# One pair of score passes for the last local tile and the compressed keys in a sparse-attention and linear-recurrence block

## The chip, the cores and the metric

The kernel runs on all eight cores of one Trainium2 chip, each core on its own share of the tokens, with no exchange between them. The metric is the device time in microseconds of the slowest core. Before the change it was 373.14 us, the median of 3 runs (372.55 to 374.6).

## The reference

A transformer block on 1024 tokens of width 1024, in float32. Two mixers read the same normalised projection. One is a sparse attention with 8 query heads in 2 key groups (4 heads each), head width 64. The other is a gated linear recurrence with 4 heads of width 128. Their outputs are joined, multiplied by `w_out` and added to the input; a squared-ReLU MLP of width 4096 follows.

What the change touches is the attention. For each query it makes three softmaxes: over 63 compressed keys, over the selected blocks (here all 16 blocks are chosen, so all keys up to the query), and over a window of 512 local keys:

```
s = jnp.einsum('bghqd,bgnd->bghqn', qb, kc).astype(jnp.float32) * scale
p_cmp = masked_softmax(s, cmp_end[None, :] <= t[:, None])
o_cmp = jnp.einsum('bghqn,bgnd->bghqd', p_cmp.astype(dtype), vc)
...
return (gb[..., 0:1] * o_cmp + gb[..., 1:2] * o_slc + gb[..., 2:3] * o_win).astype(dtype)
```

The compressed keys are made from windows of 32 tokens, 16 apart, through a small two-layer network; the kernel pads their number to 64 (`NCP`).

## The kernel before

Each core computes 128 output rows (`P`) and reads the 1024 tokens up to its own last one, in 8 tiles of 128. The engines run hand-written streams that are tied by semaphores. The order of the middle part is one list, `SCHEDULE`, built by `schedule()` (line 152): every engine walks it and does its own part of each entry. It weaves the attention with "units", which are 512-column projection products of 24 matmuls (line 1492) that only fill TensorE's time, and with the chores of the recurrence (gates, tree levels, state).

Attention goes in 16 rounds (`ROUNDS`), two per head. Round r starts with TensorE's `scores(r)` (line 1500): in an even round the queries of the head times all 1024 keys, in an odd round times the 640 local keys and the 64 compressed ones. VectorE adds the mask and takes the maximum (line 1145), ScalarE makes the exponentials (line 943), TensorE transposes them (`probs_T`, line 1533), ScalarE and VectorE copy them out, and TensorE multiplies them by the values (`values`, line 1549). The order on TensorE around the change is: second half of the transposes of round r-1, `scores(r)`, 5 fill matmuls, `values(r-1)`, 10 fill matmuls, first half of the transposes of round r.

Queries are kept as a high part and a low part (`QT_H`, `QT_L`), so each score product is a pair of passes, lines 1508 and 1509. The two have different stationary operands, and each of them has its own weight load. The keys of group g lie in `KT[g]`: 64 rows with the high part of the keys, and in the other 64 rows the low part; the compressed keys lie in a tile of their own, `kcT`. They are written once, at the stage `compressed` (about 100 us into the span): ScalarE copies both groups out of PSUM in one instruction, VectorE then subtracts to get the low parts.

After the attention, the same weave ends with the output projection (line 1389) and the MLP, whose 64 weight tiles of 512 KB stream in by DMA. Each is split by ScalarE into a high part (line 772) and by VectorE into a low part (line 544), and TensorE waits for the low part. In the last stage the tiles are called `v_raw`, `v_high`, `v_low`, and a `v_raw` buffer is loaded again once the low part of what it held is made.

Of the kernel before, what the change touches and what calls it, by code (L numbers as in the profile page):

```python
# [3 lines left out]
F32 = mybir.dt.float32  # L4
F32R = mybir.dt.float32r
# [8 lines left out]
P = 128  # L14
S = 1024
D = 1024
NT = S // P
OWN = NT - 1
KC = D // P
NH, NG, DK = 8, 2, 64  # L20
# [3 lines left out]
NCP = NCMP + 1  # L24
CMP_STEPS = CMP_LEN // 2
NW = 512 // P + 1
# [3 lines left out]
BW = 512  # L30
# [295 lines left out]
def program(nc, xT, x_own, w_b, w_main, w_cmp, c_small, c_rope, c_masks, c_tree, out):  # L326
    base = (nc.sbuf_base + 31) // 32 * 32

    def sb(name, shape, dt, at):
        return nc.alloc_sbuf_tensor_at(name, list(shape), dt, offset=base + at)  # L330
# [15 lines left out]
    wl2 = [sb(f"v_low_{i}", [P, 1024], F32R, a) for i, (_, a) in enumerate(split2_at)]  # L346

    at = {"next": RAW1_AT + RAW1 * 4096}

    def take(n):  # L350
        a = at["next"]
        at["next"] += (n + 31) // 32 * 32
        return a

    F_AT, KT_AT, QT_AT = take(16384), take(13312), take(4096)
    R_AT, T_AT, KK_AT = take(4096), take(4096), take(10752)
    V_AT = take(6784)
    PROBS_AT, PT_AT, KDT_AT = take(4096), take(4096), take(4096)
# [9 lines left out]
    f = sb("hgrn_f", [P, HH, S], F32, F_AT)  # L368
# [2 lines left out]
    T = sb("hgrn_suffix", [P, S], F32, T_AT)  # L371
    sqt = sb("head_squares", [P, 1024], F32, T_AT)
    tree = sb("tree_masks", [P, len(LEVELS), P], I32, T_AT)
    KT = [sb(f"kT_{g}", [P, (NT + NW) * P], F32R, KT_AT + 6656 * g) for g in range(NG)]
    QT_H = [sb(f"qT_high_{g}", [P, HPG, P], F32R, QT_AT + 2048 * g) for g in range(NG)]
    QT_L = [sb(f"qT_low_{g}", [P, HPG, P], F32R, (KDT_AT, QROW_AT)[g]) for g in range(NG)]
    probs = sb("probs", [P, S], F32, PROBS_AT)
# [32 lines left out]
    hT_L = sb("hiddenT_low", [P, NFT, P], F32R, R_AT)  # L410

    masks = sb("masks", [P, S + NW * P + NCP], BF16, take(2 * (S + NW * P + NCP)))
    kcT = sb("cmp_kT", [P, NG, NCP], F32R, take(4 * NG * NCP))
    vcx = sb("cmp_v", [P, NG, DK + 1], F32, take(8 * (DK + 1)))
    cst = sb("constants", [P, NCST], F32, take(4 * NCST))
    rt = sb("roots", [P, 4, 64], F32, take(1024))
# [267 lines left out]
    with nc.Block() as block:  # L684
# [86 lines left out]
        def _(act):  # L771
# [87 lines left out]
            for stage, i in SCHEDULE:  # L859
# [66 lines left out]
                elif stage == "compressed":  # L926
                    act.wait_ge(cmp_full, 1)
                    act.wait_ge(pool_set, 5)
                    copy(vcx[0:NCP, :, 0:DK], ps[0:NCP, 6, 2 * P:3 * P].rearrange("p (g d) -> p g d", g=NG)).then_inc(cmp_act, 1)
                    copy(kcT[:, :, :].rearrange("p g n -> p (g n)"), ps[:, 6, 0:NG * NCP]).then_inc(cmp_act, 1)  # L930
                elif stage == "gate_tanh":
                    act.wait_ge(hf_out, 2 * i + 2)
                    act.activation(f[:, i, :], f[:, i, :], ACT.Tanh, scale=0.5).then_inc(f_sig, 1)
# [80 lines left out]
        def _(dve):  # L1014
# [156 lines left out]
            for stage, i in SCHEDULE:  # L1171
# [34 lines left out]
                elif stage == "compressed":  # L1206
                    dve.wait_ge(cmp_act, 2)
                    for g in range(NG):
                        low = group_rows(1 - g)
                        dve.tensor_tensor(kcT[low, g, :], ps[low, 6, g * NCP:(g + 1) * NCP], kcT[low, g, :].bitcast(F32),  # L1210
                                          ALU.subtract).then_inc(cmp_dve, 1)
                elif stage == "gate_f":
                    dve.wait_ge(f_sig, i + 1)
# [171 lines left out]
        def _(pe):  # L1385
# [114 lines left out]
            def scores(r):  # L1500
                h = r // 2
                g, i = divmod(h, HPG)
                if r % (2 * HPG) == 0:
                    pe.wait_ge(q_twice, 2 * g + 2)
                    pe.wait_ge(pre_rest, pre_count("q", g + 1))

                def both_passes(o, keys, cols):
                    nc.tensor.matmul(o, QT_H[g][:, i, :], keys[:, cols], start=True, stop=False, skip_group_check=True)  # L1508
                    return nc.tensor.matmul(o, QT_L[g][:, i, :], keys[:, cols], start=False, stop=True, skip_group_check=True)  # L1509

                if r:
                    pe.wait_ge(exp_done, r)
                else:
                    pe.wait_ge(a_act, by_act(NT))
                    pe.wait_ge(a_dve, by_dve(NT))
                    pe.wait_ge(R_out, 2)
                    pe.wait_ge(cmp_dve, 2)
                c0, spans = (0, (BW, BW)) if r % 2 == 0 else (NT * P, (BW, WIN - BW))
                for b, w in enumerate(spans):
                    ins = both_passes(ps[:, 2 + b, 0:w], KT[g], slice(c0 + b * BW, c0 + b * BW + w))  # L1520
                if r % 2:
                    ins = both_passes(ps[:, 3, WIN - BW:WIN - BW + NCP], kcT[:, g, :], slice(0, NCP))
                ins.then_inc(sc_full, 1)

            def probs_T(r, g):
# [273 lines left out]
```

## Time and profile before

| | |
|---|---|
| median of 3 runs | 373.14 us |
| the profiled execution | 372.5 us |
| its span, core 4 (slowest) | 370.7 us; the eight cores 369.0 to 370.7 us |
| TensorE's granted clock | 1.0 of full speed on average in every core, 0.998 at the lowest |
| VectorE busy | 261.7 us, 71% |
| ScalarE busy | 202.6 us, 55% |
| DMA | 60.67 MB, mean 164 GB/s; some 340 GB/s in the MLP |

The span runs from the first to the last instruction of the core; 1.8 us of the profiled execution lie around it. TensorE has two rows in a profile: PE for matmuls and PEld for weight loads, which overlap the matmuls. A PE record is longer than the engine is held by it, since matmuls are pipelined: what a matmul costs is read from the distance between starts. Idle time of an engine stands in brackets, with what ended it.

### The profile page before, as it was taken

How to read it: one execution, taken by the hardware profiler on the slowest of the kernel's cores; microseconds unless marked ns; L12 is line 12 of the kernel's file. 1: busy time of each engine (PE TensorE's matmuls, PEld its weight loads, DVE VectorE, ACT ScalarE, POOL GpSimd, SP SyncE). 2: the span in 40 equal slices, each digit the busy share in tenths (PEclk: the TensorE clock that was granted, in tenths of full speed). 3: DMA queues.
4: the chain of work that ended last, by engine and by line, in shares of the span. 5: the costliest groups of instructions: out<-in, count | busy, mean ns of one | idle time of the engine just before them, and what ended most of it. 6: DMA issues, size and time to landing. Idle time of an engine off the chain costs nothing.

```text
span 370.7 us, 5295 instructions; the slowest of 8 cores (369.0 to 370.7 us)
## 1 busy us (share of the span) xinstructions
PE 361.1 (97%) x1977; PEld 306.1 (83%) x1977; DVE 261.7 (71%) x478; ACT 202.6 (55%) x299; POOL 4.9 (1%) x17
## 2 busy tenths in 40 slices
PE   7899999999999999999999999999899999999995
PEld 6688888888978888888889888888767888888884
DVE  2699237989958878578665242428899999999872
ACT  4887144764563533264212122147859999997660
POOL 0000000000000000040000000000000000000000
PEclk9999999999999999999999999999999999999999
DMA  7998301224702421025254322238398999999951
GB/s 189 324 328 302 115 1 57 70 102 110 218 14 88 127 72 57 2 88 145 70 149 113 98 87 67 92 113 215 94 249 240 309 339 346 340 316 306 347 194 57
DMA packets 17449, 60.67 MB, mean 164 GB/s; under 512 B 2064, under 2 KB 2320, under 8 KB 17424
## 3 DMA queue, kind: packets, MB, share of 16 engines
q1 hardware_dynamic: 17136, 60.07, 52.3%
q10 hardware_dynamic: 288, 0.26, 0.3%
q8 instruction: 16, 0.26, 0.3%
q14 instruction: 9, 0.07, 0.1%
HBM read 59.80 MB, written 0.52 MB: 163 GB/s over the span
## 4 chain that ended last, share of the span: by engine, by line
PE 91%; DVE 3%; DMA 2%; issue 1%; ACT 1%; SPq 0%; DVEq 0%; ACTq 0%
PE ps L1389 41%; PE ps L1492 27%; PE ps L1549 6%; PE ps L1533 3%; PE ps L1590 2%; DMA w_raw<-w_main 2%; PE ps L1509 2%; PE ps L1627 2%; PE ps L1508 2%; PE ps L1647 2%; PE ps L1575 1%; PE ps L1719 1%; PE ps L1637 1%; DVE v_low L544 1%; DVE ps L1145 1%
## 5 line engine op out<-in xcount | busy, mean ns | idle before, releaser
L544 DVE TENSOR_TENSOR v_low<-v_raw,v_high 128x1024 fp32r<-128x1024 f32 x68 | 80.0, 1219 | 6.2 <-ACT v_high L772 6.0
L772 ACT ACTIVATE v_high<-v_raw 128x1024 fp32r<-128x1024 f32 x68 | 68.4, 1054 | 8.3 <-DMA v_raw<-w_main 8.2
L544 DVE TENSOR_TENSOR w_low<-w_raw,w_high 128x1024 fp32r<-128x1024 f32 (+1 forms) x32 | 36.7, 1163 | 19.4 <-ACT w_high L772 19.4
L943 ACT ACTIVATE probs<-ps,negmax 128x1024 f32<-128x1024 f32 (+2 forms) x24 | 16.9, 739 | 47.4 <-DVE negmax L1145 47.4
L1389 PE MATMUL ps<-w_high,hT_high 128*128 128x512 f32 (+2 forms) x104 | 36.7, 353 | 2.7 <-DVE w_low L544 1.7
L1389 PE MATMUL ps<-w_low,hT_high 128*128 128x512 f32 (+2 forms) x104 | 36.4, 350 | 0.0
L1389 PE MATMUL ps<-w_high,hT_low 128*128 128x512 f32 (+2 forms) x104 | 36.3, 349 | 0.0
L1492 PE MATMUL ps<-w_high,hT_high 128*128 128x512 f32 x88 | 36.2, 411 | 0.0
L1492 PE MATMUL ps<-w_low,hT_high 128*128 128x512 f32 x88 | 35.9, 408 | 0.0
L1492 PE MATMUL ps<-w_high,hT_low 128*128 128x512 f32 x88 | 35.7, 405 | 0.0
L772 ACT ACTIVATE w_high<-w_raw 128x1024 fp32r<-128x1024 f32 (+1 forms) x32 | 31.7, 1009 | 7.3 <-PE ps L1389 4.1
L772 ACT ACTIVATE probs_T<-ps 128x512 f32<-128x512 f32 x16 | 9.6, 599 | 36.6 <-PE ps L1533 36.6
L1549 PEld LDWEIGHTS ps<-v_rows,probs_T 128*128 128x128 f32 x208 | 25.6, 191 | 1.2
L1389 PE MATMUL ps<-v_high,x1T_high 128*128 128x512 f32 x64 | 26.0, 406 | 0.1
L1492 PE MATMUL ps<-hT_low,w_high 128*128 128x512 f32 x64 | 26.0, 406 | 0.0
L1492 PE MATMUL ps<-hT_high,w_high 128*128 128x512 f32 x64 | 25.7, 402 | 0.0
L1492 PE MATMUL ps<-hT_high,w_low 128*128 128x512 f32 x64 | 25.2, 393 | 0.0
L1389 PE MATMUL ps<-v_high,x1T_low 128*128 128x512 f32 x64 | 25.1, 392 | 0.0
L1389 PE MATMUL ps<-v_high,hiddenT_high 128*128 128x512 f32 x64 | 25.0, 391 | 0.0
L1549 PE MATMUL ps<-v_rows,probs_T 128*128 128x65 f32 x208 | 24.9, 271 | 0.0
L1389 PE MATMUL ps<-v_low,x1T_high 128*128 128x512 f32 x64 | 24.9, 390 | 0.0
L1389 PE MATMUL ps<-v_high,hiddenT_low 128*128 128x512 f32 x64 | 24.9, 389 | 0.0
(215 smaller groups left out, 703.3 us busy)
## 6 DMA issues: line engine op xcount, KB each, us to landing
v_raw<-w_main SPq DMA_DIRECT2D x68, 512.0 KB, 11.0
w_raw<-w_main SPq DMA_DIRECT2D x28, 512.0 KB, 4.8
x_raw<-xT SPq DMA_DIRECT2D x7, 512.0 KB, 11.2
w_raw<-w_cmp SPq DMA_DIRECT2D x4, 512.0 KB, 5.9
w_raw<-w_b SPq DMA_DIRECT2D x4, 280.0 KB, 9.5
x<-x_own SPq DMA_DIRECT2D x1, 512.0 KB, 6.9
out<-x SPq DMA_DIRECT2D x2, 256.0 KB, 2.5
tree_masks<-c_tree SPq DMA_DIRECT2D x1, 448.0 KB, 3.3
```

Source lines behind the costliest of these rows:

```text
L544: eng.tensor_tensor(low[:, 0:w], raw[:, 0:w], high[:, 0:w].bitcast(F32), ALU.subtract).then_inc(split_low_done, 1)
L772: copy = lambda o, i: act.activation(o, i, ACT.Copy)
L943: ins = act.activation(probs[:, c:c + w], SCORES[:, c:c + w], ACT.Exp, bias=negmax[:, 2 * i + n:2 * i + n + 1], scale=-1.0)
L1389: ins = nc.tensor.matmul(o, a[i], b[j], start=first and n == 0, stop=last and n == 2, skip_group_check=True)
L1492: ins = nc.tensor.matmul(o, a, b, start=s == 0, stop=s == UNIT_MM - 1, skip_group_check=True)
L1508: nc.tensor.matmul(o, QT_H[g][:, i, :], keys[:, cols], start=True, stop=False, skip_group_check=True)
L1509: return nc.tensor.matmul(o, QT_L[g][:, i, :], keys[:, cols], start=False, stop=True, skip_group_check=True)
L1533: ins = nc.tensor.transpose(ps[0:keys, 4, n * P:(n + 1) * P], probs[:, c:c + keys], eye)
L1549: ins = nc.tensor.matmul(ps[:, 6, o:o + DK + 1], pT[:, n // 4, n % 4 * P:(n % 4 + 1) * P], v, start=n == 0 or tiles[n - 1][3] != which, st ...
L1590: ins = nc.tensor.matmul(ps[:, HID_BANK[kv], 0:NG * CW - 1], raw1[c % RAW1][:, n % 8 * P:(n % 8 + 1) * P], pairs[:, kv, n % 8, :, :].rearr ...
L1627: ins = nc.tensor.matmul(ps[:, 7, h * P:(h + 1) * P], hk[:, h, :], (qf if i == 0 else hq)[:, h, :], start=True, stop=True, skip_group_chec ...
L1647: ins = nc.tensor.matmul(ps[:, 7, cols], kdT[:, i % 2, cols], vs_[:, i % 2, cols], start=i == 0 and h == 0, stop=i == OWN - 1, skip_group_ ...
```

## The change

The tiles `KT[g]` become 64 columns wider, and the compressed keys are written to these columns; `kcT` is gone. Since the compressed keys now lie right behind the local ones, the second pair of passes of an odd round covers 192 columns (128 local and 64 compressed), and the third pair is left out. The scores land at the same columns of PSUM as before. The ScalarE copy that served both groups becomes two copies, one into each `KT[g]`. All that lies behind `KT` in SBUF up to the masks moves by 512 bytes.

```diff
-    F_AT, KT_AT, QT_AT = take(16384), take(13312), take(4096)
+    F_AT, KT_AT, QT_AT = take(16384), take(NG * KT_BYTES), take(4096)
...
-    KT = [sb(f"kT_{g}", [P, (NT + NW) * P], F32R, KT_AT + 6656 * g) for g in range(NG)]
+    KT = [sb(f"kT_{g}", [P, (NT + NW) * P + NCP], F32R, KT_AT + KT_BYTES * g) for g in range(NG)]
+    cmp_cols = slice((NT + NW) * P, (NT + NW) * P + NCP)
...
-    kcT = sb("cmp_kT", [P, NG, NCP], F32R, take(4 * NG * NCP))
...
-                    copy(kcT[:, :, :].rearrange("p g n -> p (g n)"), ps[:, 6, 0:NG * NCP]).then_inc(cmp_act, 1)
+                    for g in range(NG):
+                        ins = copy(KT[g][:, cmp_cols], ps[:, 6, g * NCP:(g + 1) * NCP])
+                    ins.then_inc(cmp_act, 1)
...
-                        dve.tensor_tensor(kcT[low, g, :], ps[low, 6, g * NCP:(g + 1) * NCP], kcT[low, g, :].bitcast(F32),
+                        dve.tensor_tensor(KT[g][low, cmp_cols], ps[low, 6, g * NCP:(g + 1) * NCP], KT[g][low, cmp_cols].bitcast(F32),
                                           ALU.subtract).then_inc(cmp_dve, 1)
...
-                c0, spans = (0, (BW, BW)) if r % 2 == 0 else (NT * P, (BW, WIN - BW))
+                c0, spans = (0, (BW, BW)) if r % 2 == 0 else (NT * P, (BW, WIN + NCP - BW))
                 for b, w in enumerate(spans):
                     ins = both_passes(ps[:, 2 + b, 0:w], KT[g], slice(c0 + b * BW, c0 + b * BW + w))
-                if r % 2:
-                    ins = both_passes(ps[:, 3, WIN - BW:WIN - BW + NCP], kcT[:, g, :], slice(0, NCP))
                 ins.then_inc(sc_full, 1)
```

TensorE in the score passes of round 1, before. The names end in buffer numbers (kT_116 are the keys of group 0), and 128x128 is the size of the moving operand, keys by columns:

```order
L1508 MATMUL ps<-kT_116,qT_high_118 128x512
L1509 MATMUL ps<-kT_116,qT_low_120 128x512
L1508 MATMUL ps<-kT_116,qT_high_118 128x128
L1509 MATMUL ps<-kT_116,qT_low_120 128x128
L1508 MATMUL ps<-cmp_kT,qT_high_118 128x64
L1509 MATMUL ps<-cmp_kT,qT_low_120 128x64
L1492 MATMUL ps<-hT_low,w_high_54 128x512
L1492 MATMUL ps<-hT_high,w_low_61 128x512
```

The same place after the change (the same lines of code are numbered 3 higher):

```order
L1511 MATMUL ps<-kT_116,qT_high_118 128x512
L1512 MATMUL ps<-kT_116,qT_low_120 128x512
L1511 MATMUL ps<-kT_116,qT_high_118 128x192
L1512 MATMUL ps<-kT_116,qT_low_120 128x192
L1495 MATMUL ps<-hT_low,w_high_54 128x512
L1495 MATMUL ps<-hT_high,w_low_61 128x512
```

Four short matmuls became two, and the fill matmuls follow them directly. This holds in each of the 8 odd rounds; nothing else of TensorE's order moves, and neither VectorE, GpSimd nor the DMA queue has a row more or less or a new wait.

ScalarE at the stage `compressed`, before:

```order
L772 ACTIVATE cmp_v<-ps 64x2x64
L772 ACTIVATE cmp_kT<-ps 128x128
L899 ACTIVATE qT_low_120<-constants 64x512
L908 ACTIVATE qT_high_118<-ps,constants 64x512
L772 ACTIVATE qT_high_118<-qT_high_118 64x512
L908 ACTIVATE qT_high_119<-ps,constants 64x512
```

and after:

```order
L773 ACTIVATE cmp_v<-ps 64x2x64
L773 ACTIVATE kT_116<-ps 128x64
L773 ACTIVATE kT_117<-ps 128x64
L900 ACTIVATE qT_low_120<-constants 64x512
L909 ACTIVATE qT_high_118<-ps,constants 64x512
L773 ACTIVATE qT_high_118<-qT_high_118 64x512
L909 ACTIVATE qT_high_119<-ps,constants 64x512
```

One instruction more stands ahead of the copies that make the queries of both groups.

## Rows read from the trace of the kernel before

**Rows 1.** First part of the page: busy time, share of the span, instructions

```profile
PE 361.1 (97%) x1977; PEld 306.1 (83%) x1977; DVE 261.7 (71%) x478; ACT 202.6 (55%) x299; POOL 4.9 (1%) x17
```

**Rows 2.** The page's chain that ended last, by engine

```profile
PE 91%; DVE 3%; DMA 2%; issue 1%; ACT 1%; SPq 0%; DVEq 0%; ACTq 0%
```

**Rows 3.** Waits of PE over the span: total, times, longest, us

```profile
PE ps L1533 <- ACT probs L943: 0.3, 1, 0.3
PE ps L1627 <- DVE hgrn_A L1291: 0.2, 1, 0.2
```

**Rows 4.** Timeline of PE, score passes of round 1: start us, us, operation

```profile
111.05 0.23 PE L1508 MATMUL ps<-kT,qT_high 128*128 128x128 f32 x1
111.11 0.27 PE L1509 MATMUL ps<-kT,qT_low 128*128 128x128 f32 x1
111.22 0.24 PE L1508 MATMUL ps<-cmp_kT,qT_high 128*128 128x64 f32 x1
111.30 0.28 PE L1509 MATMUL ps<-cmp_kT,qT_low 128*128 128x64 f32 x1
111.41 0.47 PE L1492 MATMUL ps<-hT_low,w_high 128*128 128x512 f32 x1
111.73 0.39 PE L1492 MATMUL ps<-hT_high,w_low 128*128 128x512 f32 x1
111.96 0.40 PE L1492 MATMUL ps<-hT_high,w_high 128*128 128x512 f32 x1
```

**Rows 5.** Timeline of PEld (weight loads), the same stretch

```profile
111.05 0.19 PEld L1509 LDWEIGHTS ps<-kT,qT_low 128*128 128x128 f32 x1
...
111.27 0.19 PEld L1509 LDWEIGHTS ps<-cmp_kT,qT_low 128*128 128x128 f32 x1
...
111.50 0.19 PEld L1492 LDWEIGHTS ps<-hT_high,w_low 128*128 128x128 f32 x1
```

**Rows 6.** Timeline of PE, passes of 256 columns at the start of the kernel

```profile
15.10 0.28 PE L1389 MATMUL ps<-w_high,hT_high 128*128 128x256 f32 x1
...
16.55 0.30 PE L1389 MATMUL ps<-w_high,hT_high 128*128 128x280 f32 x1
```

**Rows 7.** Timeline of DVE, ACT and PE around round 9

```profile
177.53 0.43 DVE L1286 TENSOR_TENSOR hgrn_q<-hgrn_q,hgrn_f 128x256 f32<-128x256 f32 x1 [1.69 <-PE ps L1627]
...
179.37 0.81 DVE L1145 CUSTOM_DVE_ANT_0 ps<-ps,masks 128x640 f32<-128x640 f32 x1
...
180.46 1.00 ACT L943 ACTIVATE probs<-ps,negmax 128x640 f32<-128x640 f32 x2 [4.61 <-DVE negmax L1145]
...
182.44 1.23 DVE L544 TENSOR_TENSOR w_low<-w_raw,w_high 128x1024 fp32r<-128x1024 f32 x1 [2.01 <-ACT w_high L772]
...
185.62 1.16 PE L1627 MATMUL ps<-hgrn_q,hgrn_k 128*128 128x128 f32 x8 [0.22 <-DVE hgrn_A L1291]
```

**Rows 8.** Timeline of ACT, DVE and PE from stage compressed to round 0

```profile
100.96 0.27 ACT L772 ACTIVATE cmp_v<-ps 64x128 f32<-64x128 f32 x1 [0.27 <-PE ps L1601]
101.13 0.26 ACT L772 ACTIVATE cmp_kT<-ps 128x128 fp32r<-128x128 f32 x1
101.41 0.63 ACT L899 ACTIVATE qT_low<-constants 64x512 fp32r<-64x512 f32 x1
...
104.94 0.69 DVE L1251 TENSOR_TENSOR hgrn_f<-ps,row_roots 128x512 f32<-128x512 f32 x1
105.78 1.23 DVE L1145 CUSTOM_DVE_ANT_0 ps<-ps,masks 128x1024 f32<-128x1024 f32 x1
```

**Rows 9.** Windows: us; PE, PEld, DVE, ACT, POOL busy; clock; DMA share, GB/s

```profile
300.00:320.00 20.00, 20.00 (x98) 16.55 (x97) 19.02 (x30) 19.10 (x24) 0.00 (x0) 1.00 1.00 346
```

**Rows 10.** Timelines of the last weight tiles, core 4, then core 2

```profile
357.89 4.81 DVE L544 TENSOR_TENSOR v_low<-v_raw,v_high 128x1024 fp32r<-128x1024 f32 x4 [1.66 <-ACT v_high L772]
...
363.29 0.39 PE L1389 MATMUL ps<-v_high,hiddenT_high 128*128 128x512 f32 x1
...
358.31 1.22 DVE L544 TENSOR_TENSOR v_low<-v_raw,v_high 128x1024 fp32r<-128x1024 f32 x1 [0.84 <-ACT v_high L772]
```

More of the change, by code:

```diff
@@ L348, in program @@
     at = {"next": RAW1_AT + RAW1 * 4096}
+    KT_BYTES = 4 * ((NT + NW) * P + NCP)
     def take(n):
```

## The prediction, made before the changed kernel ran

> **What bounds the kernel now.** I read the page's busy times first: TensorE is busy for 97% of the span, no other engine for more than 71% [rows 1]. The chain of waits says the same in another way, 91% of it is TensorE [rows 2]. So a matmul that goes is time that goes, unless TensorE waits somewhere behind it for something that does not come earlier too. The waits of TensorE show where that could be. In the attention there are only two: 0.3 us for the first exponentials and 0.2 us for `hgrn_A`, the merged tree level of the recurrence [rows 3]. Last I looked at the MLP, where the DMA share is 1.00 and ScalarE and VectorE are both busy for some 19 of 20 us, while TensorE is busy for all 20 [rows 9]. There the streams are close to each other, and the question is whether the weights still come in time.
>
> **What a short pass costs.** In round 1 the passes of 128 columns start at 111.05 and 111.11, those of 64 columns at 111.22 and 111.30, the first fill matmul at 111.41 and the second at 111.73 [rows 4]. The starts of short passes are uneven, and the 0.32 us behind the first fill matmul is more than the 0.23 us between the second and the third. The weight loads explain both: one starts at 111.05, the third of the run at 111.27 and the fifth at 111.50, so a load starts every 0.1125 us (0.45 / 4), whether the pass between them has 128 or 64 columns [rows 5]. The loads stay one matmul ahead, and the last one's delay shows up behind the fill matmul. From 111.05 to 111.73 are 0.68 us: four short passes at 0.1125 and one of 512 columns at 0.23. A short pass is thus paid by its weight load, not by its columns.
>
> What does a pass of 192 columns cost? The trace has none, so I bound it. From below it is the 0.1125 us of one load. From above it is a pass of 256 columns: twelve of them lie between 15.10 and 16.55, 0.121 us each [rows 6]. By columns alone, at the 0.23 us of a 512 pass, 192 would stream in 0.086 us, which is hidden under a load of 0.1125. I take 0.1125. An odd round then pays 2 x 0.1125 in place of 4 x 0.1125 and saves 0.225 us, with 0.208 (4 x 0.1125 less 2 x 0.121) as the lower end. The granted clock is 1.00, the 2.4 GHz level [rows 9], and TensorE has no gap here by which it would fall.
>
> The Trainium skill ("TensorE: Matmul & The Clock Gate", section "Back-to-back issue gap") puts the pace of a stream of weight loads and matmuls with 128 columns at about 81 ns, less than the 0.1125 us of the rows; by that figure a round would save 0.16 us and seven rounds 1.1 us. The measured pace decides.
>
> **Where the saving arrives.** There are 8 odd rounds. The question for each is whether TensorE is the one that is waited for behind it. Between round 1 and round 9 TensorE waits for nothing, so the savings of rounds 1, 3, 5 and 7 move everything behind them, the other engines too, since their attention work is released by TensorE.
>
> Round 9 is different. Its score passes stand just behind a tree level. VectorE, which that tree level released at 177.53, has no further need of TensorE until it releases it: it takes the maximum of round 9 at 179.37 without having been idle, ScalarE makes the exponentials from 180.46 and then a weight split, VectorE goes on with that weight's low part at 182.44 (2.01 us idle for ScalarE) and then with its copies and the next merge, and TensorE starts its tree product at 185.62, having waited 0.22 us [rows 7]. The passes that get shorter lie beside this stretch, not on it. TensorE arrives 0.225 us earlier at 185.4 and waits 0.45 us in place of 0.22. Round 9 gives nothing.
>
> Rounds 11, 13 and 15 have no such wait behind them, and give theirs. So 7 x 0.225 = 1.58 us come out of the attention (7 x 0.208 = 1.46 at the lower end; 8 x 0.225 = 1.80 if round 9 gives too).
>
> **The extra copy.** ScalarE's copy of the compressed keys, 128 columns for both groups, holds it for 0.28 us (101.13 to 101.41). A copy of 64 partitions and 128 columns ahead of it holds it for 0.17 [rows 8]. Two copies of 64 columns cost between 2 x 0.14, no more than now, and 2 x 0.28, so the cost is 0 to 0.28 us; I take 0.1. It moves the copies of the queries, with them the low parts on VectorE, then `hgrn_f` (104.94, 0.69 long, ends at 105.63), and then the maximum of round 0 at 105.78. There are 0.15 us of room between the last two [rows 8], and what is over that reaches the 0.3 us wait for the first exponentials [rows 3] and makes it longer. With 0.1 nothing arrives, with 0.28 it is 0.13. I count 0.03. VectorE's subtractions have the same sizes as before, and all that changes for them is the address.
>
> **The MLP.** If everything behind round 15 moves by the same amount, DMA included, nothing changes there. The buffers for the last 54 weight tiles are loaded again when the low part of an older tile is made, and VectorE's first splits of that stage follow from TensorE's last units. So the stream starts earlier by as much as TensorE does, and I cost this at nothing; if the stream stayed where it is, it would cost what the second rival below says. The cover is thin though: the last low part on core 4 is done at 362.70 (357.89 + 4.81) and TensorE wants it at 363.29 [rows 10].
>
> **The sum.** 1.58 - 0.03 = 1.55 us. The profiled execution took 372.5 us, which gives 370.95. That execution lies 0.64 us under the median of 373.14, so against the median the forecast is 371.6 us.
>
> **Rivals.**
>
> *Columns decide, not passes (10%).* If the array's columns were what counts, 128 + 64 and 192 would cost the same, two times 192 columns either way, and the time would stay at 373.1. The rule for isolated matmuls in the Trainium skill (same page and section) says nearly that: columns over 2.4 GHz plus about 2.5 ns, and never under some 25 ns. Against it stand the rows: 384 columns in four short passes take 0.45 us, while 512 columns in one take 0.23 [rows 4]. It would need the wide pass to cost twice a narrow one, which the 256-column passes at 0.121 speak against [rows 6].
>
> *The weight stream does not move (14%).* In the MLP the DMA queues are full [rows 9]. If the end of the stream is set by bandwidth from a point that does not shift with TensorE, the last low part still comes at 362.70, and TensorE, wanting it at 363.29 - 1.55 = 361.74, waits 0.96. The gain shrinks to 0.6 us: 372.5. For it speaks the 1.66 us that VectorE sat idle ahead of the last four tiles, waiting for ScalarE [rows 10]; against it, that buffers and not the calendar release the loads.
>
> *The last tiles come later than before (8%).* Other issue times mix the packets of eight cores in another way. The last low part comes at 359.53 on core 2 and at 362.70 on core 4 [rows 10], a spread of 3.2 us within one execution. Lateness against TensorE counts from 0.59 us on, and from 0.59 + 1.55 = 2.14 us on the kernel gets slower than before. With one spread more (3.2) TensorE waits 2.6 and the time is 373.14 - 1.55 + 2.6 = 374.2. For more than 0.5% it takes 4.0 us.
>
> **Chances and range.** The forecast has 68%, the others 10, 14 and 8. By itself the forecast spans 370.9 to 372.3: the bounds of its terms (1.33 to 1.80 us saved) and about half a microsecond for how medians of this kernel scatter. With the rivals, the range is 370.5 to 373.3. A difference under 0.5%, 1.87 us, can hardly be told from none here. The forecast is a gain of 1.55, just inside. So "same" is likeliest, 0.62. "Faster" has 0.33: about four in ten of the forecast's share, if round 9 gives too or the medians fall that way. "Slower" has 0.05, from the last rival and a bad median.
>
> **What would show it.** PE has 1961 records, 16 fewer. In an odd round the distance from the start of the first 192 pass to the second fill matmul is 0.45 us in place of 0.68; if it is 0.68, columns decide. TensorE's wait for `hgrn_A` is 0.45 us and still one; if it stays 0.2 or goes, round 9 counted. The wait for the first exponentials stays within 0.3 to 0.4. The last score pass of round 15, the first product of the MLP and the last one all come about 1.5 us earlier. The prediction is wrong if TensorE waits for `v_low` in the last ten microseconds, or if the 192 pass takes more than 0.125 us.

## The result, and the profile after the change

Over 22 runs each, the changed kernel takes 372.72 us (median) and the kernel before 373.63 us. The ratio is 0.996 with a 95% interval of 0.9946 to 0.9974, which of 373.63 us is 1.5 us less (1.0 to 2.0). The forecast was 1.55 us less. Both kernels also had executions near 393 us, at a lowered clock; the ratio leaves them out. The two medians lie only 0.91 us apart because the other executions of each kernel fall into two groups, of which the changed kernel has more in the upper one: before, 11 around 373.05 and 6 around 374.44; after, 8 around 371.30 and 10 around 372.83. From group to group the gain is 1.75 and 1.61 us.

In the page of after the busy times and the chain read:

```profile
PE 361.7 (98%) x1961; PEld 306.0 (82%) x1961; DVE 261.4 (70%) x478; ACT 202.4 (55%) x300; POOL 4.9 (1%) x17
PE 91%; DVE 3%; DMA 2%; issue 1%; ACT 1%; SPq 0%; DVEq 0%; ACTq 0%
```

There are 16 matmuls and 16 weight loads fewer and one ScalarE instruction more [rows 1]; the bound is the same [rows 2]. But the profiled execution of after took 372.72 us against 372.5 before, and its span is 370.9 us against 370.7. Read alone, that says that nothing was gained. The next two rows show what hides the gain. They are of after's core 1, timeline of VectorE (start us, duration us):

```profile
107.54 0.69 DVE L1254 TENSOR_TENSOR hgrn_f<-ps,row_roots 128x512 f32<-128x512 f32 x1
108.32 1.23 DVE L1148 CUSTOM_DVE_ANT_0 ps<-ps,masks 128x1024 f32<-128x1024 f32 x1
```

The maximum of round 0 starts at 108.32, where core 4 of before had it at 105.78 [rows 8]. These 2.54 us were lost long before the changed code. Here is what the chain has for the first weight tile that it names, and the window from 10 to 20 us (us; PE, PEld, DVE, ACT, POOL busy; clock; DMA share, GB/s), after, core 1:

```profile
2.10 8.03 DMA w_raw<-w_main
...
10.00:20.00 10.00, 8.15 (x37) 6.59 (x36) 4.63 (x5) 7.01 (x8) 0.00 (x0) 0.83 1.00 320
```

and the same of before, core 4:

```profile
2.11 7.03 DMA w_raw<-w_main
...
10.00:20.00 10.00, 8.47 (x44) 7.30 (x45) 7.12 (x7) 8.10 (x10) 0.00 (x0) 1.00 1.00 324
```

The first tile took 1.0 us longer to land, and in the ten microseconds behind it TensorE was granted 0.83 of its clock on average; from 14 to 16 us it was 0.50, the lower level of 1.2 GHz. The first 198 matmuls behind the tile took 37.16 us in place of 35.61, 1.55 more. Together these make up the 2.54 us. TensorE had gaps ahead of 14 us in both executions. The changed code runs only later, and the start differs from core to core as well: the first score pass starts between 103.6 and 104.7 us in the execution of before and between 104.3 and 107.2 in that of after. The slowest core of all ten executions in the upper group of after had a mean clock of 0.991 to 0.995. So from here on I count from the first score pass. Three pairs of starts, each before and after, divide the rest of the kernel:

| stretch | before, core 4 | after, core 1 | gain |
|---|---|---|---|
| maximum of round 0 to `hgrn_q` (rounds 0 to 8) | 105.78 to 177.53: 71.75 | 108.32 to 179.03: 70.71 | 1.04 |
| `hgrn_q` to the tree product (beside round 9) | 177.53 to 185.62: 8.09 | 179.03 to 187.12: 8.09 | 0.00 |
| tree product to the product of the last weight tile | 185.62 to 363.29: 177.67 | 187.12 to 364.11: 176.99 | 0.68 |

The three gains are 1.72 us. The starts of before are in [rows 7, 8, 10], those of after in the fence above and below. For all eight cores I use one measure, called the **interval** in what follows: from TensorE's first score pass to the start of VectorE's last operation, mean of the eight cores. It is 262.21 us before and 260.58 after, 1.63 us less, and its spread over the cores is 0.24 and 0.15 us.

**The short passes.** After, core 1, round 1, timeline of TensorE's matmuls, then of its weight loads:

```profile
113.36 0.40 PE L1512 MATMUL ps<-kT,qT_low 128*128 128x512 f32 x1
113.60 0.26 PE L1511 MATMUL ps<-kT,qT_high 128*128 128x192 f32 x1
113.69 0.27 PE L1512 MATMUL ps<-kT,qT_low 128*128 128x192 f32 x1
113.80 0.42 PE L1495 MATMUL ps<-hT_low,w_high 128*128 128x512 f32 x1
114.05 0.39 PE L1495 MATMUL ps<-hT_high,w_low 128*128 128x512 f32 x1
...
113.60 0.19 PEld L1512 LDWEIGHTS ps<-kT,qT_low 128*128 128x128 f32 x1
113.71 0.19 PEld L1495 LDWEIGHTS ps<-hT_low,w_high 128*128 128x128 f32 x1
113.82 0.19 PEld L1495 LDWEIGHTS ps<-hT_high,w_low 128*128 128x128 f32 x1
```

From the first 192 pass to the second fill matmul are 0.45 us (113.60 to 114.05), where [rows 4] had 0.68 (111.05 to 111.73). The loads still start every 0.11 us, now with 192 columns between them, as with 128 and 64 before [rows 5].

**Round 9.** After, core 1, VectorE from the tree level on, then TensorE up to the product that waits:

```profile
179.03 0.43 DVE L1289 TENSOR_TENSOR hgrn_q<-hgrn_q,hgrn_f 128x256 f32<-128x256 f32 x1 [1.69 <-PE ps L1628]
...
180.87 0.81 DVE L1148 CUSTOM_DVE_ANT_0 ps<-ps,masks 128x640 f32<-128x640 f32 x1
...
183.94 1.23 DVE L545 TENSOR_TENSOR w_low<-w_raw,w_high 128x1024 fp32r<-128x1024 f32 x1 [2.01 <-ACT w_high L773]
...
186.32 0.39 PE L1495 MATMUL ps<-w_high,hT_high 128*128 128x512 f32 x1
187.12 1.16 PE L1628 MATMUL ps<-hgrn_q,hgrn_k 128*128 128x128 f32 x8 [0.41 <-DVE hgrn_A L1294]
```

Every distance on VectorE is that of [rows 7]: 1.84 us to the maximum of round 9, 4.91 to `w_low`, 8.09 to the product, and the idle times in brackets are 1.69 and 2.01 again. Only TensorE's bracket grew, from 0.22 to 0.41. The waits of TensorE over the span say it once more (total, times, longest, us):

```profile
PE ps L1628 <- DVE hgrn_A L1294: 0.4, 1, 0.4
PE ps L1392 <- DVE v_low L545: 0.4, 2, 0.2
PE ps L1534 <- ACT probs L946: 0.3, 1, 0.3
```

**The copies.** After, core 1, timeline of ScalarE at the stage `compressed`:

```profile
103.50 0.27 ACT L773 ACTIVATE cmp_v<-ps 64x128 f32<-64x128 f32 x1 [0.28 <-PE ps L1602]
103.67 0.32 ACT L773 ACTIVATE kT<-ps 128x64 fp32r<-128x64 f32 x2
104.01 0.63 ACT L900 ACTIVATE qT_low<-constants 64x512 fp32r<-64x512 f32 x1
```

The two copies hold ScalarE for 0.34 us (103.67 to 104.01), the one before for 0.28 [rows 8].

**The end of the weight stream.** After, core 1, VectorE's last low parts and the first TensorE product that needs the last of them:

```profile
359.39 3.75 DVE L545 TENSOR_TENSOR v_low<-v_raw,v_high 128x1024 fp32r<-128x1024 f32 x3 [0.64 <-ACT v_high L773]
...
364.11 0.39 PE L1392 MATMUL ps<-v_high,hiddenT_high 128*128 128x512 f32 x1
```

The last low part is done at 363.14 and wanted at 364.11: 0.97 us of room, where [rows 10] had 0.59. These two cores alone mislead, though. The room of the eight cores is 0.59 to 3.73 us before (mean 2.51) and 0.09 to 1.91 after (mean 1.17); the smallest is core 7's, where the low part is done at 362.02, the product starts at 362.11 and the one behind it 0.305 us later in place of 0.227. Whether the change or the execution took that room is answered below, by experiments that gain as much. The `v_low` waits of the list above are two, and both lie near 270 us, in the output projection.

**Round by round.** A round's length is the distance between the starts of two rounds' first score passes, mean of eight cores, read from the timelines:

```
round      0    1    2    3    4    5    6    7     8     9    10    11   12   13   14
before  5.87 8.21 8.01 8.21 8.00 8.21 8.00 8.21 10.29 10.89 11.11 11.34 9.34 9.55 9.35
after   5.87 7.97 7.96 7.97 7.96 7.99 7.96 7.99 10.35 10.90 11.11 11.12 9.34 9.33 9.35
gain     .00  .24  .05  .24  .04  .22  .04  .22  -.06  -.01   .00   .22  .00  .22  .00
```

They add up to 1.43 us at the start of round 15; the passes of round 15 itself bring it to 1.65, and 1.63 are left at the last operation of VectorE. The even rounds 2, 4 and 6 gain 0.13 together, which no step of the prediction has.

**Round 8.** It loses 0.06 us, and that is a wait that no list shows. TensorE's first tree product of the recurrence needs `hgrn_q_plain`, a copy of ScalarE. Before, core 4, then after, core 1:

```profile
172.96 0.39 PE L1492 MATMUL ps<-w_low,hT_high 128*128 128x512 f32 x1
...
174.40 0.39 PE L1495 MATMUL ps<-w_low,hT_high 128*128 128x512 f32 x1
174.67 0.57 PE L1628 MATMUL ps<-hgrn_q_plain,hgrn_k 128*128 128x128 f32 x3
...
173.99 0.58 ACT L773 ACTIVATE hgrn_q_plain<-ps 128x512 f32<-128x512 f32 x1
```

Before, the product started at 173.18, 0.227 us behind the fill ahead of it (mean of eight cores), so it did not wait; after, it starts 0.280 behind it. In both it starts 0.10 us behind the end of ScalarE's copy and 4.47 behind the start of VectorE's maximum of round 8. VectorE and ScalarE thus set the pace here too, and TensorE, which had no room before, now comes 0.05 us too early. The brackets count from the modelled end of a matmul (0.39 us for one that holds the engine for 0.23), so a wait this short stays hidden; it shows in the distance between starts.

### The profile page after: what moved, and what is told of

Read it like the earlier page. It is cut to its first block, busy times and chain, and to the rows that moved or that the text cites. A ratio compares the mean times of both kernels' runs of the same rounds, so it can differ in the third digit from the quotient of the medians.

```text
span 370.9 us, 5264 instructions; the slowest of 8 cores (368.1 to 370.9 us)
## 1 busy us (share of the span) xinstructions
PE 361.7 (98%) x1961; PEld 306.0 (82%) x1961; DVE 261.4 (70%) x478; ACT 202.4 (55%) x300; POOL 4.9 (1%) x17
## 4 chain that ended last, share of the span: by engine, by line
PE 91%; DVE 3%; DMA 2%; issue 1%; ACT 1%; SPq 0%; DVEq 0%; ACTq 0%
PE ps L1392 41%; PE ps L1495 27%; PE ps L1550 6%; PE ps L1534 3%; DMA w_raw<-w_main 2%; PE ps L1591 2%; PE ps L1628 2%; PE ps L1648 2%; PE ps L1512 2%; PE ps L1511 2%; PE ps L1576 1%; PE ps L1720 1%; PE ps L1638 1%; DVE v_low L545 1%; DVE ps L1148 1%
## 5 line engine op out<-in xcount | busy, mean ns | idle before, releaser
L1392 PE MATMUL ps<-w_high,hT_low 128*128 128x512 f32 (+2 forms) x104 | 37.1, 356 | 0.0
L1392 PEld LDWEIGHTS ps<-w_high,hT_high 128*128 128x128 f32 x104 | 20.0, 193 | 6.4 <-DVE w_low L545 2.3
```

What stands on the lines that cost most here:

```text
L1392: ins = nc.tensor.matmul(o, a[i], b[j], start=first and n == 0, stop=last and n == 2, skip_group_check=True)
```

## The experiments

The theory: a score pass of up to about 256 columns costs its weight load; 0.22 us come from each odd round but round 9, where VectorE's wait for ScalarE sets the pace; the rest of the kernel follows TensorE. The rivals: columns decide; the new layout in SBUF gives or takes something by itself; the extra copy costs; the end of the weight stream does not move.

From the kernel with 512 columns on, the experiments ran on other chips, where TensorE was granted 0.81 of its clock in much of the MLP; the kernel before took 385 to 390 us there. For them I compare the marks up to round 15, where the clock is 1.00; the rows that show it stand further below. Where no number of executions is given, a kernel ran once.

### The layout without the joined passes

The joined tile and the two copies stay; the third pair of passes comes back.

```diff
-(BW, WIN + NCP - BW)
+(BW, WIN - BW)
...
+                if r % 2:
+                    ins = both_passes(ps[:, 3, WIN - BW:WIN - BW + NCP], KT[g], cmp_cols)
```

> The compressed keys lie behind the local keys and ScalarE makes two copies, as after the change, but the odd rounds keep their third pair: passes of 128 and of 64 columns, read from the joined tile. Measure for this and the other looks: the time from the start of the first score pass (round 0) to the start of VectorE's last operation, mean over the eight cores; it leaves the uneven start of the kernel out and is 262.21 us before and 260.58 us after the change. My theory (a short pass is paid by its weight load, the layout is free): 262.2, as before. Rival (part of the gain comes from the layout, from where the tiles lie): 261.9 or less. Rival (the extra ScalarE copy costs on the path, hidden in the sum): 262.3 or more. Wait for hgrn_A 0.2 us.

Measured: 373.06 us, interval 262.22 (before 262.21); every mark of the 16 rounds lies within 0.02 us of the kernel before. TensorE in round 1, core 0:

```profile
112.00 0.23 PE L1511 MATMUL ps<-kT,qT_high 128*128 128x128 f32 x1
112.06 0.27 PE L1512 MATMUL ps<-kT,qT_low 128*128 128x128 f32 x1
112.17 0.24 PE L1511 MATMUL ps<-kT,qT_high 128*128 128x64 f32 x1
112.25 0.28 PE L1512 MATMUL ps<-kT,qT_low 128*128 128x64 f32 x1
112.36 0.47 PE L1495 MATMUL ps<-hT_low,w_high 128*128 128x512 f32 x1
112.68 0.39 PE L1495 MATMUL ps<-hT_high,w_low 128*128 128x512 f32 x1
```

It is [rows 4] again, 0.68 us from 112.00 to 112.68. The 512 bytes by which the tiles move, the addresses of the compressed keys and the second copy are worth nothing. All of the gain comes with the joined passes.

### Round 9 alone, and all odd rounds but round 9

The same edit, once with `r != 9` and once with `r == 9` as the condition of the third pair.

> Only round 9 has the joined pass of 192 columns, the other seven odd rounds keep passes of 128 and 64. Theory (what round 9 saves is lost in the wait for the tree merge): from first score pass to last VectorE operation 262.2 us, as before, and the wait for hgrn_A 0.4 in place of 0.2. Rival (each of the eight rounds gives a little less, 0.20): 262.0.

> All odd rounds but round 9 have the joined pass. Theory: from first score pass to last VectorE operation 260.6 us, as after the change, with the wait for hgrn_A back at 0.2. Rival (each of eight rounds gives 0.20): 260.8.

Measured for round 9 alone: 372.37 us, interval 262.25. Its waits of TensorE, core 2:

```profile
PE ps L1630 <- DVE hgrn_A L1294: 0.4, 1, 0.4
```

Measured for the other seven: 370.61 us, interval 260.55, and on core 7:

```profile
PE ps L1630 <- DVE hgrn_A L1294: 0.2, 1, 0.2
```

With one round changed nothing is gained and the wait grows; with that round left out everything is gained (260.55 against 260.58) and the wait is as before. What round 9 saves is waited away some 7 us later: shown from both sides.

The kernel in which all odd rounds but round 9 are changed also tells of the end of the weight stream, as it gains what the change gains. Its last low part has 0.82 to 3.30 us of room over the eight cores, 2.30 on average. The layout alone, which gains nothing, has 1.54 to 2.91, 2.33 on average. So the gain does not eat the room, and the 1.17 of after's profiled execution is scatter between executions.

### The second pair 256 columns wide

The pair takes the last 256 columns of the joined tile, so the odd rounds score some keys twice and get other probabilities.

```diff
-                c0, spans = (0, (BW, BW)) if r % 2 == 0 else (NT * P, (BW, WIN + NCP - BW))
+                c0, spans = (0, (BW, BW)) if r % 2 == 0 else (NT * P, (BW, 256))
                 for b, w in enumerate(spans):
-                    ins = both_passes(ps[:, 2 + b, 0:w], KT[g], slice(c0 + b * BW, c0 + b * BW + w))
+                    end = c0 + b * BW + w if r % 2 == 0 or b == 0 else (NT + NW) * P + NCP
+                    ins = both_passes(ps[:, 2 + b, 0:w], KT[g], slice(end - w, end))
```

> The second pair of an odd round has 256 columns in place of 192; it reads the last 256 columns of the joined tile, so the odd rounds score other keys than the reference's and their softmaxes differ; the work of the other engines keeps its size. It measures what 64 more columns cost. Theory (a pass costs the larger of its load, 0.1125 us, and its columns, 0.444 ns each): 256 columns cost 0.114 to 0.121, two of them 0.00 to 0.02 us more a round, so 260.6 to 260.75 us from first score pass to last VectorE operation. Rival (columns count): 2 x 64 x 0.444 ns = 0.057 us a round, seven rounds 0.40, so 261.0.

Measured: 370.81 us, interval 260.90. That is over the 260.6 to 260.75 of the theory and nearer to the rival's 261.0. TensorE in round 1, core 3:

```profile
111.30 0.28 PE L1511 MATMUL ps<-kT,qT_high 128*128 128x256 f32 x1
111.43 0.28 PE L1512 MATMUL ps<-kT,qT_low 128*128 128x256 f32 x1
111.54 0.39 PE L1495 MATMUL ps<-hT_low,w_high 128*128 128x512 f32 x1
111.77 0.39 PE L1495 MATMUL ps<-hT_high,w_low 128*128 128x512 f32 x1
```

From the first pass of the pair to the second fill matmul are 0.47 us against 0.45. From the round's first pass to the second fill, averaged over rounds and cores, it is 1.014 us against 1.005 with 192 columns and 1.225 with the four short passes. So a third more columns costs 0.009 us a round, and "columns decide" (0.057) is out. That accounts for 0.06 of the 0.32 us in the interval (seven rounds). The largest part of the rest, 0.17, is in rounds 2, 4 and 6, whose fill matmuls start 231.3 to 231.6 ns apart here, 228.3 to 228.4 in after, 230.8 to 230.9 in before. This is the 0.13 us of the table above, here in reverse. Why a run of the same matmuls on the same tiles goes at one pace or the other was not found; with round 9 alone changed, rounds 2, 4 and 6 ran at 231.6 ns, and with the layout alone, which is the same program up to round 9, at 230.8 to 230.9. The pace goes with the kernel and not with the chip: in the changed kernel's second profile, from another chip, it is 228.3 to 228.4 again.

### The second pair 512 columns wide, and no second pair

The 256 above becomes 512 in the one; in the other the spans of an odd round are `(BW,)`, so that the last local tile and the compressed keys are not scored at all.

> As the kernel with 256 columns, but the second pair of an odd round has 512 (the last 512 columns of the joined tile; the odd rounds score other keys than the reference's). From the first score pass to VectorE's last operation, mean over cores: 260.58 after the change, 260.90 with 256 columns. Theory (a pass costs the larger of its load, 0.111 us, and its columns): a pair costs 2 x (0.229 - 0.111) = 0.236 us a round more than with 192, seven rounds 1.65, and up to 0.3 for a slower pace of the fill matmuls, so 262.2 to 262.5; an odd round then looks like an even one. Rival (columns count from the first on): from 256 columns on 2 x 256 x 0.444 ns = 0.227 a round, seven rounds 1.59, so 262.5, and then 256 columns should have cost 0.40 us more in the passes themselves than 192.

> The second pair of the odd rounds is left out altogether, so the last local tile and the compressed keys are not scored; masks, maxima, exponentials, transposes and value products stay. It asks whether the MLP's weight stream follows TensorE when it comes still earlier. Theory (the stream is released by TensorE and moves with it): seven rounds save 2 x 0.111 more each, 1.55 us, so 259.0 us from the first score pass to VectorE's last operation, TensorE's wait for v_low stays at 0.4 us in all, and the wait for hgrn_A grows from 0.4 to 0.6. Rival (the stream stays where it is; the last low part had 0.6 us of room before the change): TensorE waits for v_low in the last ten us and the time stays at 260 or more.

Measured, with 512 columns: 386.17 us; rounds 0 to 15 take 134.70 us (after 133.16, before 134.59), and rounds 1, 3, 5, 7, 11 and 13 are 0.23 to 0.27 us longer than with 192 columns. Two passes cost by their columns here: 2 x (0.23 - 0.1125) = 0.235. Together with the 0.009 of 256 columns this sets the bend between 256 and 512.

Measured, with no second pair: 381.23 us, and rounds 0 to 15 take 132.27, only 0.89 less than after, where six rounds of 0.22 would be 1.33. Its waits of TensorE, core 6:

```profile
PE ps L1628 <- DVE hgrn_A L1294: 0.7, 1, 0.7
```

The wait grows once more, by what round 9 saves. Rounds 1, 5, 7, 11 and 13 give 0.21 to 0.25 each, but round 3 gives 0.01, and rounds 2, 4, 6 and 8 lose 0.03 to 0.16 each. In round 6 that is the pace of the fills (231.6 ns against 228.4). Rounds 3 and 8 are waits that again no list shows. In round 3 TensorE reaches `values(2)` before VectorE's copy of the transposed exponentials: on core 6 the copy ends at 130.74 and the first product starts at 130.88, 0.35 us behind the fill ahead of it, and that product holds TensorE for 0.13 in place of 0.06. In round 8 the tree product stands 0.445 us behind its fill where after has 0.280, still 0.10 behind ScalarE's copy and 4.47 behind VectorE's maximum. The expectation had no room for any of it, so it missed.

### One ScalarE copy into both groups' tiles

```diff
-    KT = [sb(f"kT_{g}", [P, (NT + NW) * P + NCP], F32R, KT_AT + KT_BYTES * g) for g in range(NG)]
+    kT_both = sb("kT", [P, NG, (NT + NW) * P + NCP], F32R, KT_AT)
+    KT = [kT_both[:, g, :] for g in range(NG)]
...
-                    for g in range(NG):
-                        ins = copy(KT[g][:, cmp_cols], ps[:, 6, g * NCP:(g + 1) * NCP])
-                    ins.then_inc(cmp_act, 1)
+                    copy(kT_both[:, :, cmp_cols], ps[:, 6, 0:NG * NCP].rearrange("p (g n) -> p g n", g=NG)).then_inc(cmp_act, 1)
```

> Both key tiles are one tensor, so that ScalarE copies the compressed keys of both groups in one instruction again (128 columns, two stretches); the passes are as after the change. Theory (the extra copy of 0.06 us is hidden in the room ahead of the first maximum): 260.6 us from first score pass to VectorE's last operation, wait for the first exponentials 0.27 as before, and the time ahead of the first score pass no shorter. Rival (the extra copy costs what it takes, 0.06): TensorE's first transpose of round 0 comes 0.06 us earlier against the first score pass.

Measured: 383.25 us; all marks of rounds 0 to 15 lie within 0.01 us of after (133.16), and the wait for the first exponentials is 0.3. Ahead of the first score pass the copy costs nothing either: from the product that ScalarE's copies wait for to that pass are 4.00 us in before and in after. The 0.06 us of the second copy is hidden.

### The tree product two fills later

If round 9 pays for a wait, moving the product that waits should give it back. `schedule()` sets the place of each tree level by a count of fills:

```diff
-        trees = end("HQ", 0) + 31 + 8 * l
+        trees = end("HQ", 0) + 31 + 8 * l + (2 if l >= 3 else 0)
```

> The joined passes as after the change, and the tree products from the fourth level on stand two fill matmuls later in the order, the first of them being the one that waits 0.41 us for hgrn_A. Theory (what round 9 saves is lost only because that product comes too early): TensorE does 2 x 0.23 us of fill in the place of the wait, the wait goes, and from first score pass to VectorE's last operation it is 260.2 us, 0.4 less than after the change. Rival (VectorE's chain is the bound of this stretch, and the wait turns up at the next tree product or at the state products): the wait moves to another line and 260.5 or more remain.

Measured: 383.68 us. At round 10 the kernel is 0.68 us ahead of after, at round 12 level again (both 133.16 at round 15). TensorE on core 0:

```profile
204.24 0.40 PE L1495 MATMUL ps<-w_high,hT_high 128*128 128x512 f32 x1
205.03 1.13 PE L1648 MATMUL ps<-hgrn_v,hgrn_kT 128*128 128x128 f32 x8 [0.39 <-DVE hgrn_A L1294]
```

The `hgrn_A` wait has moved from the tree product to the state product, because the last tree level was moved as well and the state product follows it closely. The rival had it right.

### Only the fourth level's product later, with one copy

Now only `l == 3` is moved, and the single copy is kept. It ran beside the changed kernel and the one with no second pair on one chip, and a second time on another.

```diff
+        trees = end("HQ", 0) + 31 + 8 * l + (2 if l == 3 else 0)
```

> The changed kernel with both key tiles in one tensor (one ScalarE copy) and with the product of the fourth tree level alone two fill matmuls later in the order; the later levels and the state products stay where they are. Theory (only the order made round 9's saving vanish; the earlier try moved the wait to the state product because it moved that level's successors too): the wait for hgrn_A goes from 0.41 to under 0.1, from the first score pass of round 0 to that of round 15 it is 132.75 us, 0.41 less than after the change, and the ratio to before is 0.9949 (1.9 us less). Rival (VectorE's chain is the bound over the whole of the tree): the wait turns up at the next level's product or at the state product and 133.1 us remain.

> The changed kernel itself once more, in the same call as the ones it is to be compared with. From the first score pass of round 0 to that of round 15, mean over cores: 133.16 us (134.59 before the change); wait for hgrn_A 0.4. Ratio to before 0.996 (1.5 us less).

> The second pair of the odd rounds left out, once more, beside the changed kernel on the same chip, since the granted clock was down to about 0.8 in the MLP in the call before. Theory (the weight stream moves with TensorE): from the first score pass of round 15 to VectorE's last operation it takes as long as in the changed kernel less 0.22 us for round 15's own pair, about 127.2 us at full clock, and TensorE waits for v_low 0.4 us in all. Rival (the stream stays): that stretch is longer than in the changed kernel by what the attention gained, about 0.7 us, with a wait for v_low in the last ten us.

> The kernel with one key tensor and the fourth tree level's product two fill matmuls later, timed again, since the chip of the call before held the clock at about 0.8 in the MLP. Theory (the attention gains 1.43 from the joined passes and 0.67 more from the wait that is gone, all of which arrives): ratio to before 0.994, 2.3 us less than before; from the first score pass of round 0 to that of round 15 132.49 us, and to VectorE's last operation 259.9 at full clock (260.58 after the change). Rival (the extra 0.67 us is taken back in the MLP, whose weights then come late): 260.4 or more, with waits for v_low over 0.5 us.

Measured on the first chip: before 389.87 us, the changed kernel 388.15, this one 387.94 (medians of 11, 8 and 11 runs), no second pair 386.96 (median of 3). On the second chip: before 385.19 (383.54 to 385.92), this one 382.80 (381.75 to 384.55, 11 executions each), 2.4 us or 0.6% less. These times are long because of the clock, as the windows of the changed kernel's slowest core show (us; PE, PEld, DVE, ACT, POOL busy; clock; DMA share, GB/s):

```profile
120.00:180.00 60.00, 60.00 (x348) 51.46 (x348) 46.28 (x85) 26.13 (x35) 4.01 (x6) 1.00 0.27 83
...
300.00:320.00 20.00, 20.00 (x83) 16.65 (x83) 16.57 (x28) 16.78 (x21) 0.00 (x0) 0.81 0.99 344
```

In the attention the clock is 1.00. There the changed kernel repeats its marks to 0.01 us, and the combined one is 0.67 us ahead at round 15, the same on both chips. The wait is gone; TensorE on core 0:

```profile
186.50 0.39 PE L1494 MATMUL ps<-w_high,hT_low 128*128 128x512 f32 x1
186.74 1.05 PE L1627 MATMUL ps<-hgrn_q,hgrn_k 128*128 128x128 f32 x8
187.54 0.48 PE L1494 MATMUL ps<-w_high,hT_high 128*128 128x512 f32 x1
187.86 0.39 PE L1494 MATMUL ps<-w_low,hT_high 128*128 128x512 f32 x1
```

The product starts 0.24 us behind the fill ahead of it. In after it started 0.80 us behind it (186.32 to 187.12), which is 0.57 over the 0.23 of a fill, though the bracket said 0.41. And it then held TensorE for 0.99 us, up to the transposes (core 1 of after), where it now holds it for 0.80. The transposes and the product have changed places. In after the two short groups stand one behind the other, so that the slow first fill behind a short group (0.32 in place of 0.23) comes once; here two fills stand between them and it comes twice, 0.09 us back. So 0.57 + 0.19 - 0.09 = 0.67. The expectation took the bracket for the price of the wait, and so was a quarter of a microsecond short.

```profile
188.11 0.60 PE L1534 MATMUL ps<-constants,probs 128*128 128x128 f32 x4
188.47 0.48 PE L1495 MATMUL ps<-w_low,hT_high 128*128 128x512 f32 x1
```

(These two are core 1 of after, behind its product at 187.12.)

In the total time the same 0.67 us are not shown. On the first chip the medians of the combined kernel and of the changed one lie 0.21 us apart, inside each other's ranges (387.21 to 388.17 but for one, and 387.28 to 390.87). That it beats the kernel before is measured on both chips, all at the lowered clock; that it beats the changed kernel is shown for the attention alone, and for the whole at full clock it was not run.

With no second pair, the changed kernel's 133.16 us to round 15 become 132.32, and its 270.60 us to VectorE's last operation become 269.62: 0.84 less at the one, 0.98 less at the other. The second difference is a mean over cores that lie 3 to 4 us apart at this clock, so it is rough. It agrees with an MLP that follows TensorE when it comes earlier still, and no `v_low` wait stands in the list of TensorE's waits.

## Why the prediction was right, and where it was not

- **TensorE bounds, and a pass that goes is time that goes.** Right: the chain is 91% TensorE in both, and of the 1.54 us that the pairs of rounds 1 to 7 and 11 to 15 give, all but some 0.05 is there at the end.
- **A short pass is paid by its weight load.** The price is right: 0.45 us from the first 192 pass to the second fill, as said. Averaged, an odd round saves 0.220 us (1.225 less 1.005), where the step had 0.225. The lower end, 0.208, came from 256-column passes at 0.121 us; in this place even those cost only 0.0045 us a pass more than 192 (1.014 less 1.005, over two passes). The figure of the Trainium skill ("TensorE: Matmul & The Clock Gate", section "Back-to-back issue gap"), 81 ns for a load and a matmul of 128 columns, doesn't agree: here the loads start 0.11 us apart, before and after. That it is the load which costs, and not something else that every pass has, was not separated: each of the 1961 matmuls has a load of its own.
- **Round 9 gives nothing.** Right, shown by two experiments from both sides. The wait is 0.41 in place of 0.45, the first size missed: the bracket went up by 0.19 us, not 0.225. The sum doesn't hang on it.
- **The other seven rounds give theirs.** Right but for one place: 7 x 0.220 = 1.54 for the 1.58 of the sum. "Between round 1 and round 9 TensorE waits for nothing" held for the kernel before, but it is no statement on room. In round 8 there was none, and 0.05 us of what round 7 saved is waited away at the first tree product (0.280 us between starts in place of 0.227).
- **The extra copy.** The mechanism held, the size was off: 0.06 us on ScalarE and not 0.1, and nothing on the path where 0.03 was counted.
- **The MLP costs nothing.** Right within 0.02: 1.65 us behind the passes of round 15 and 1.63 at the last operation. The mean room of the last tile was smaller in the profiled execution of after (1.17 us for 2.51), but not in the experiment with the same gain (2.30 for 2.33), so the stream moved with TensorE. On core 7 of after the cover was gone: 0.09 us of room and 0.08 us lost. By its own sign, a wait for `v_low` in the last ten microseconds, the prediction missed there; 0.08 us on one core of eight is not the 0.96 of the rival. That buffers and not the calendar release the loads is consistent with it; no experiment stopped the stream by itself.
- **What the sum did not have.** The fill matmuls of some rounds run at 228 to 230 in place of 231 ns. That gives 0.13 us in rounds 2, 4 and 6 and 0.05 in the odd ones, which are 1.59 us shorter together (1.37 up to round 13 and 0.22 in round 15) where their pairs make 1.54. Rounds 8 to 10 take 0.07 back, 0.05 of it by the wait in round 8, and 0.02 are lost behind round 15: 1.54 + 0.18 - 0.09 = 1.63. So the 1.55 of the sum is near in part by luck: 0.04 too much for the pairs and 0.03 too much for the copy nearly cancel, and the 0.18 and 0.09 that it had no term for leave 0.09. A cause for the pace was not found.
- **The rivals.** "Columns decide" fell with the 256-column pair. "The stream does not move" and "the last tiles come later" would have shown as `v_low` waits in the last ten microseconds; seven cores have none, and core 7 has the 0.08 us told above.
- **The time.** The gain is as forecast; the level is 1.1 us higher, 372.72 for 371.6, inside the range. Half of that is the base: the forecast counted from 373.14, a median of three runs, and 22 runs put it at 373.63. The rest is scatter: 10 of the 18 executions of after at full clock fall into the upper group, against 6 of 17 before.

## What to carry to other kernels

In float32 passes like these, each with its own weight load, every pass of up to about 256 columns cost 0.11 to 0.12 us: lay operands that are multiplied by the same stationary side next to each other, and count passes, not columns. Before summing over repetitions, look behind each one for a wait whose releaser does not hang on the matmuls that get shorter, and for a place without room where such a wait will arise; there the saving is waited away. And a gain of a few tenths of a per cent is to be read between two marks of the same core, since the start of the kernel scatters by more.

## What the runs showed that I had not expected

- A wait that shows as 0.41 us of idle time costs 0.67. The bracket counts from the modelled end of the last matmul, and the distance between starts has 0.57 us too many; the product behind it also goes slower by 0.1 (1.16 against 1.05). For the same reason waits of up to 0.13 us more between starts than usual (0.05 in round 8, 0.08 on core 7, 0.13 in round 3 of the kernel with no second pair) show in no bracket at all.
- A stream of the same 512-column matmuls runs at 226 to 227 or at 231 to 236 ns from start to start. Which one it is changes with edits several microseconds away, and is worth some 0.05 us in a round of 15 fills.
- 256 columns cost 0.0045 us a pass more than 192, and 512 some 0.12 more (a pair made its round 0.23 to 0.27 us longer).
- The cores of other chips were granted 0.81 of the clock in much of the MLP (0.87 on average from 280 to 300 us and 0.81 from 300 to 320 on the core shown), where TensorE was busy all the time and the DMA share was 0.99, and 1.00 in the attention. The kernel before takes 385 to 390 us there in place of 373.
